# The normalisation of a recurrence's output: in a stage of its own, or inside the neighbourhood attention stage

### What does this kernel compute?

```python
    s_fin, ys = lax.scan(rwkv_step, s0.astype(f32), seq)
    ys = jnp.moveaxis(ys, 0, 1)
    o = ys[:, :, 0] + jnp.flip(ys[:, :, 1], 1)
    mu = jnp.mean(o, -1, keepdims=True)                    # over the 64 values of each of 4 heads
    var = jnp.mean(jnp.square(o - mu), -1, keepdims=True)
    o = ((o - mu) * lax.rsqrt(var + GN_EPS)).reshape(B, T, C) * P['rwkv_ln_w'][l] + P['rwkv_ln_b'][l]
    coef = jnp.sum(jnp.sum(r_h[:, :, None] * k_dh * P['rwkv_r_k'][l], -1, keepdims=True), 2)
    o = o + (coef * v_h).reshape(B, T, C)
...
    o_n = neighbourhood_attention(qn, kn, vn, k_ctx, v_ctx, P['na_rpb'][l]) * jax.nn.silu(g_n)
...
    y = x + gate * (jnp.concatenate([o_r, o_n, o_m], -1) @ P['w_out'][l])
```

### What does the change do?

The function of the scan output stage and its call are dropped. Its loads, sums and store move into the neighbourhood stage. GpSimd does the whole-tile passes (some in four parts), VectorE the sums over each head in four parts after steps 8 to 11 and 16 to 19, ScalarE the square root after step 21, VectorE the reciprocal after step 22. The bonus terms are loaded one after the other, on GpSimd's DMA queue, into the tile that is free by then.

```diff
@@ dropped
-def phase_scan_output(core, l):
...
@@ phase_neighbourhood
+        osum = sb("o_sum", [P, NT, D_RWKV])
+        other = sb("o_other", [P, NT, D_RWKV])
+        ln = sb("o_ln", [P, 2, D_RWKV])
+        mean = sb("o_mean", [P, NT * N_RWKV])
+        var = sb("o_var", [P, NT * N_RWKV])
+        gn_eps = sb("o_eps", [P, 1])
...
+        PARTS = 4
+        G = NT * N_RWKV // PARTS
+        MEAN_AT, VAR_AT, ROOT_AT, SCALE_AT = 8, 16, 21, 22
...
+                for i, t in enumerate((osum, other)):
+                    sp.dma_start(t[:, :, :], d["scan_tok"][i * TOK:(i + 1) * TOK, :].rearrange("(t p) c -> p t c", p=P)).then_inc(o_in, 16)
+                sp.dma_start(ln[:, :, :], d["rwkv_ln"][bass.ds(l, 1), :, :].rearrange("a i c -> a (i c)").broadcast_to([P, 2 * D_RWKV])
+                             .rearrange("p (i c) -> p i c", i=2)).then_inc(o_in, 16)
...
-                for hp in range(HP):
+                tt = nc.gpsimd.tensor_tensor
+
+                def tables(hp):
                     for e in range(2):
                         pool.wait_ge(bias_done, 4 * hp + 2 * e + 2)
                         nc.gpsimd.tensor_copy(blocks(hp % 2, e)[0:GRID, 0:8, :], bias[0:GRID, hp % 2, e, 3:11, :])
                         pool.drain()
                         nc.gpsimd.tensor_copy(blocks(hp % 2, e)[GRID:P, 1:9, :], bias[GRID:P, hp % 2, e, 4:12, :]).then_inc(table_done, 1)
                         pool.drain()
+
+                def rows(t, k):
+                    return by_row(t)[:, k * G:(k + 1) * G, :]
+
+                def spread(t, k):
+                    return t[:, k * G:(k + 1) * G].unsqueeze(2).broadcast_to([P, G, HD])
+
+                def load_bonus(i):
+                    pool.dma_start(other[:, :, :], d["bonus_tok"][i * TOK:(i + 1) * TOK, :].rearrange("(t p) c -> p t c", p=P)).then_inc(bonus_in, 16)
+
+                tables(0)
+                pool.wait_ge(o_in, 48)
+                for k in range(PARTS):
+                    tt(rows(osum, k), rows(osum, k), rows(other, k), ALU.add).then_inc(o_summed, 1)
+                tables(1)
+                for k in range(PARTS):
+                    pool.wait_ge(mean_done, k + 1)
+                    nc.gpsimd.tensor_scalar(mean[:, k * G:(k + 1) * G], mean[:, k * G:(k + 1) * G], 1.0 / HD, None, ALU.mult).then_inc(mean_scaled, 1)
+                    pool.wait_ge(mean_scaled, k + 1)
+                    tt(rows(osum, k), rows(osum, k), spread(mean, k), ALU.subtract).then_inc(o_centred, 1)
+                    pool.wait_ge(o_centred, k + 1)
+                    tt(rows(other, k), rows(osum, k), rows(osum, k), ALU.mult).then_inc(o_squared, 1)
+                pool.wait_ge(var_done, PARTS)
+                load_bonus(0)
+                tt(osum[:, :, :], osum[:, :, :], ln[:, 0, :].unsqueeze(1).broadcast_to([P, NT, D_RWKV]), ALU.mult).then_inc(o_centred, 1)
+                pool.wait_ge(o_centred, PARTS + 1)
+                pool.wait_ge(scale_done, 1)
+                for k in range(PARTS):
+                    last = tt(rows(osum, k), rows(osum, k), spread(mean, k), ALU.mult)
+                last.then_inc(o_centred, 1)
+                pool.wait_ge(o_centred, PARTS + 2)
+                for i in range(2):
+                    pool.wait_ge(bonus_in, 16 * (i + 1))
+                    tt(flat(osum), flat(osum), flat(other), ALU.add).then_inc(bonus_added, 1)
+                    pool.wait_ge(bonus_added, i + 1)
+                    if i == 0:
+                        load_bonus(1)
+                        tt(osum[:, :, :], osum[:, :, :], ln[:, 1, :].unsqueeze(1).broadcast_to([P, NT, D_RWKV]), ALU.add).then_inc(o_centred, 1)
+                        pool.wait_ge(o_centred, PARTS + 3)
+                pool.dma_start(d["mix_tok"][:, 0:D_RWKV].rearrange("(t p) c -> p t c", p=P), osum[:, :, :]).then_inc(o_sent, 16)
+                tables(2)
+                pool.wait_ge(o_sent, 16)
...
+                    if i == ROOT_AT:
+                        act.wait_ge(var_done, PARTS)
+                        nc.scalar.activation(var[:, :], var[:, :], ACT.Sqrt, scale=1.0 / HD, bias=gn_eps[:, :]).then_inc(root_done, 1)
...
+                nc.vector.memset(gn_eps[:, :], GN_EPS)
...
+                    if MEAN_AT <= i < MEAN_AT + PARTS:
+                        k = i - MEAN_AT
+                        dve.wait_ge(o_summed, k + 1)
+                        nc.vector.tensor_reduce(mean[:, k * G:(k + 1) * G], by_row(osum)[:, k * G:(k + 1) * G, :], AX, ALU.add).then_inc(mean_done, 1)
+                    if VAR_AT <= i < VAR_AT + PARTS:
+                        k = i - VAR_AT
+                        dve.wait_ge(o_squared, k + 1)
+                        nc.vector.tensor_reduce(var[:, k * G:(k + 1) * G], by_row(other)[:, k * G:(k + 1) * G, :], AX, ALU.add).then_inc(var_done, 1)
+                    if i == SCALE_AT:
+                        dve.wait_ge(root_done, 1)
+                        nc.vector.reciprocal(mean[:, :], var[:, :]).then_inc(scale_done, 1)
...
-            with core.phase():
-                phase_scan_output(core, l)
```

More of the change, by code:

```diff
@@ L1535, in phase_neighbourhood @@
         out_sent = [core.sem(f"n_out{i}_sent") for i in range(N_OUT)]
+        o_in, bonus_in, o_sent = (core.sem(f"o_{n}") for n in ("in", "bonus_in", "sent"))
+        o_summed, mean_done, mean_scaled, o_centred, o_squared, var_done, root_done, scale_done, bonus_added, o_ready = (
+            core.sem(f"o_{n}") for n in ("summed", "mean_done", "mean_scaled", "centred", "squared", "var_done", "root_done", "scale_done", "bonus_added", "ready"))
+        PARTS = 4
+        G = NT * N_RWKV // PARTS
+        MEAN_AT, VAR_AT, ROOT_AT, SCALE_AT = 8, 16, 21, 22
+        flat = lambda t: t[:, :, :].rearrange("p t c -> p (t c)")
+        by_row = lambda t: t[:, :, :].rearrange("p t (h c) -> p (t h) c", c=HD)
         def builds(i):
```

### Where does the old version spend its time?

One profiled execution on the slowest core, in us unless ns is written; L12 is line 12 of the kernel. 1 busy time (PEld: TensorE's weight loads), 2 busy tenths in 40 slices (PEclk: granted clock), 3 DMA queues, 4 the chain that ended last, 5 costly groups with the idle time before them and its releaser, 6 DMA issues. The chain is left out here.

```text
span 6684.1 us, 154882 instructions
## 1 busy us (share of the span) xinstructions
PE 5652.2 (85%) x66428; PEld 3479.4 (52%) x66428; DVE 3219.4 (48%) x7056; ACT 1854.2 (28%) x4224; POOL 704.2 (11%) x846
## 2 busy tenths in 40 slices
PE   5999995999397589997989999778866955999979
PEld 1444444888264345554434444368863633555544
DVE  0233334444565567775313333444446644777733
ACT  0111112333153234443111111133323522444411
POOL 0000002443100000000000000034321000000000
PEclk9999997999698789998999999889987977999989
DMA  7211113222301100002331111132221011000033
GB/s 255 82 51 49 56 43 90 84 77 64 102 13 27 43 20 12 13 12 83 138 134 49 56 49 47 62 91 78 80 91 48 13 40 38 12 14 12 11 130 119
DMA packets 346400, 416.23 MB, mean 62 GB/s; under 512 B 103638, under 2 KB 276694, under 8 KB 344718
## 3 DMA queue, kind: packets, MB, share of 16 engines
q1 hardware_dynamic: 321424, 336.72, 15.7%
q0 software_dynamic: 15504, 60.96, 2.9%
q10 hardware_dynamic: 8816, 8.96, 0.4%
HBM read 263.23 MB, written 143.33 MB: 61 GB/s over the span
## 5 line engine op out<-in xcount | busy, mean ns | idle before, releaser
L585 PE MATMUL a_ps_p<-a_w,a_hT 128*128 128x512 f32 (+1 forms) x3808 | 1605.7, 582 | 0.6 <-DVE a_hT L439 0.6
L585 PEld LDWEIGHTS a_ps_p<-a_w,a_hT 128*128 128x128 f32 x3808 | 721.8, 191 | 846.6 <-issue 819.7
L2226 PE MATMUL t_ps_s<-l_kT_all,t_qT 96*32 96x288 f32 x12288 | 886.0, 413 | 15.4 <-DMA t_qT<-mla_q 15.4
L2168 DVE CUSTOM_DVE_ANT_0 t_raw<-t_ps_s,t_zero 128x576 f32<-128x576 f32 x768 | 566.3, 737 | 322.2 <-PE t_ps_s L2226 309.5
L2146 ACT ACTIVATE t_raw<-t_raw,t_top 128x576 f32<-128x576 f32 x768 | 586.0, 764 | 16.8 <-issue 1.4
L2184 DVE STREAM_TRANSPOSE t_probsT<-t_raw 128x576 f32<-128x576 f32 x768 | 587.7, 766 | 0.1
L397 ACT ACTIVATE a_proj<-a_ps_p 128x512 f32<-128x512 f32 (+1 forms) x238 | 139.4, 586 | 1322.0 <-PE a_ps_p L585 1315.5
L2524 PE MATMUL e_ps_y<-e_w,e_mT 128*128 128x512 f32 x1088 | 477.4, 597 | 13.8 <-DMA e_w<-w_out 13.8
L2252 PE MATMUL t_ps_o<-t_probsT,l_v_all 128*64 128x128 f32 x6912 | 420.4, 276 | 77.7 <-DVE t_out L2194 77.7
L2226 PEld LDWEIGHTS t_ps_s<-l_kT_all,t_qT 96*32 96x32 f32 x12288 | 335.1, 110 | 285.1 <-issue 52.1
L2252 PEld LDWEIGHTS t_ps_o<-t_probsT,l_v_all 128*64 128x64 f32 x6912 | 377.8, 137 | 167.3 <-DVE t_probsT L2184 122.8
(11 more groups left out here) (295 smaller groups left out, 8436.5 us busy)
## 6 DMA issues: line engine op xcount, KB each, us to landing
s_feat<-conv_rwkv SPq DMA_DIRECT2D x68, 704.0 KB, 5.1
m_w<-w_mod SPq DMA_DIRECT2D x12, 2048.0 KB, 7.9
a_w<-w_in SPq DMA_DIRECT2D x12, 2048.0 KB, 18.8
conv_rwkv<-a_cv SPq DMA_DIRECT2D x34, 640.0 KB, 3.0
feat_attn<-a_fT SPq DMA_DIRECT2D x34, 576.0 KB, 3.5
a_x<-stream SPq DMA_DIRECT2D x34, 512.0 KB, 3.9
e_x<-stream POOLq DMA_DIRECT2D x34, 512.0 KB, 6.3
e_mix<-mix_tok SPq DMA_DIRECT2D x34, 512.0 KB, 5.6
```

The source lines that it names most:

```text
L585: mm = nc.tensor.matmul(ps_p[c % 4][:, 0:hi - lo], hT[:, k, :], w[:, k, lo:hi], start=(k == 0), stop=(k == KD - 1))
L2168: nc.vector.tensor_tensor_reduce(raw[:, u % N_RAW, j, :, :], ps_s[:, n % SLOTS, :, 0:HALF * W], zero[:, :, :], -1.0, 3.0e38, ALU.add, ALU. ...
L2226: mm = nc.tensor.matmul(ps_s[rows, n % SLOTS, a, 0:HALF * W], qT[:, t % 2, 2 * hp + e, j * W:(j + 1) * W], kT[:, a * HALF:(a + 1) * HALF, ...
```

### What were the times without the change?

| | before |
|---|---|
| time, median of 3 | 6680.09 us (6676.85 to 6686.16) |
| profiled execution, its own time | 6685.52 us |
| its span in the profile | 6684.1 us |
| mean granted TensorE clock, share of full speed | 0.931 |
| PE busy | 5652.2 us, 85% |
| DVE busy | 3219.4 us, 48% |
| ACT busy | 1854.2 us, 28% |
| POOL busy | 704.2 us, 11% |
| granted clock at 1660 to 1694 us (end of the scans) | 1.00 |
| granted clock at 1722 to 1774 us (scan output) | 0.50 |
| granted clock at 1774 to 1802 us (neighbourhood begins) | 0.50 |
| granted clock at 1802 to 1822 us | 0.87 |
| granted clock at 1882 to 1922 us (its loop) | 1.00 |

### What happened to the run time?

The edit saved 2.6% of the run time.

| | before | after |
|---|---|---|
| time, median of 4 | 6681.26 us (6676.85 to 6686.16) | 6504.00 us (6494.77 to 6508.53) |
| ratio to before, 95% interval | | 0.9744 (0.9733 to 0.9755) |
| profiled execution, its own time | 6685.52 us | 6508.53 us |
| its span | 6684.1 us | 6507.1 us |
| scan output stage, layers 1 and 2 | 88.4 and 88.1 us | none |

The kernel became 177.3 us faster; 6517 us had been predicted. A neighbourhood stage is counted here from its first load (`n_flip`) to the first memset of the stage behind it (`l_v_all`). The stage that was dropped had 176.5 us, and the stage that took over its work grew by 1.8 + 0.6 = 2.4 us. The loop, from its first copy `n_oT`<-`n_ps_o` to its last, grew by 0.55 us in each layer; nearly all the rest of layer 1, 1.1 us, came before the first copy.

The account below looks back on a forecast made before the run. The two stages run serially, so the dropped one is wholly on the path; in the loop TensorE and VectorE alternate, so inserted VectorE work mostly is too. 6680 - 176.5 + 14 = 6518 us; predicted 6517, range 6495 to 6550 us.

Parts of the forecast that it names:

- The serial stage is wholly saved: Separate scan output stage, run before the neighbourhood stage: dropping it with its barrier takes away 88.4 + 88.1 = 176.5 us.
- The eight quarter sums lie on the path and cost 7 us a layer: VectorE in the neighbourhood loop: eight quarter reductions of about 1.2 us, less some idle time, add 7 us a layer.
- The table loads cost 2 us a layer: ScalarE in the neighbourhood loop: loading Sqrt's table and Exp's again, 1.3 us each with slack beside them, adds 2 us.
- A warmer TensorE at the start gives 2 us a layer back: Neighbourhood stage's first pairs: TensorE no longer stands still for 90 us, so less runs at half clock, 2 us back.
- GpSimd's passes are hidden: Beside the neighbourhood loop: eight full passes, about 100 us of some 280, hidden; third pair's tables some 15 us early.
- The slower outcome: Neighbourhood loop: reciprocal or custom operation waits like L1288, 16 passes each stop VectorE 12.6 us; 6730 us, slower 0.02.
- That sums do not wait: VectorE's reductions in the neighbourhood loop should not wait for GpSimd's passes as L1288 (4.4 us) did; L1294 never stretched.

Follow-up runs that it names:

- the first four experiments: Changed kernel with: scan output stage put back, 6678.81 us; arithmetic left out, 6496.97; one more sum in 45 of 48 steps, 6519.51; four steps' sums in one, 6518.28.

### Why was the prediction right, and which of its terms was not?

The time came out at 6504 us, 13 us under the 6517 predicted, in the range and on the side that was forecast. It was right by its large term; the whole time, which differs by some 10 us either way between executions, could not have told a cost of 14 us from none. By steps:

- **The serial stage is wholly saved: right, and it is the main cause.** It was read as 88.4 + 88.1 = 176.5 us between the first loads of two stages; the measured gain is 177.3 us. With the stage put back in front, and the moved work kept, the kernel took 1.0001 times the time of before (0.9992 to 1.0011), and the restored stage measured 87.7 and 88.0 us.
- **The eight quarter sums lie on the path and cost 7 us a layer: wrong.** The prediction took each inserted 1.2 us, less the 0.59 us of idle time ahead of VectorE's next copy, for time on the path, because that copy waits so little. The idle gap of the engine is only part of what a step absorbs. The other part is the 0.74 us that lay between the end of that copy and the moment when TensorE, still busy with transposes, came to read it. So with a sum of 1.28 us in front the copy came about 0.5 us late and TensorE did not wait. That holds for six of the eight sums. The other two stand in steps where VectorE has 0.39 us more of its own work, and cost 0.27 us each. The loop grew by 0.55 us a layer, and with the arithmetic left out it was 0.55 us shorter again. One more sum in nearly every step was free where it stood alone away from the edges, cost about 0.27 us at the edges (the first two and last two query tiles of each 16), and about 1.1 us where it made two sums in a step; the four sums of a group put into one step made the stage 8 to 10 us longer a layer.
- **The table loads cost 2 us a layer: nothing measurable.** ScalarE's two loads of 1.28 us fall after step 21, where the starts of the loop's copies keep their distance from those of the kernel before to 0.1 us.
- **A warmer TensorE at the start gives 2 us a layer back: it gave nothing.** The first copy of the loop came 35.6 and 34.0 us after the stage's first load, against 34.5 and 34.0 before; in the experiments it took 34.3 to 35.4 us. TensorE still stood idle for 13.7 us while the stage's first loads landed, and the granted clock was 0.50 from 1700 to 1718 us, as it was at the start of that stage before the change.
- **GpSimd's passes are hidden: right.** They took some 72 us a layer and not 100, and end before the third pair's tables are due; the tables were ready 18.9 us ahead of their first use, where about 15 us had been expected.
- **The slower outcome, VectorE waiting for GpSimd's passes in the loop: rightly held unlikely, and it is a real mechanism.** The small reciprocal kept its 154 ns (153 to 157) and the custom operation its 1.02 us while passes ran. That sums do not wait had been read from the reduction L1294, which shows nothing of the kind: it began at 1754.65 us, when GpSimd's last pass had ended at 1750.03 us. The reduction L1286 shows it: it ran inside a pass, from 1726.88 us, and took the same 4.69 us. After the change the two sums that ran beside a pass took 1.28 us like the others. With one small tensor_scalar from SBUF to SBUF added in nearly every step, that one stretched from 0.19 to as much as 6.84 us and ended with the pass, and the stage grew by 21.1 and 24.4 us. The Trainium skill, page "SBUF — State Buffer", section "Who interferes with whom", says that a tensor_scalar can run in a mode that takes the ports shared with GpSimd, that whichever of the two engines issues first then holds them for the whole instruction while the other waits, and that tensor_reduce never takes part; this case's trace agrees, with 1.28 us for the sums and 6.81 us for the tensor_scalar.

The sums, the table loads and the warmer start made +14 us in the prediction; the stages show +2.4 us, of which the loops have 1.1 us. The last 3 us are in the rest of the program, whose length moved by 13 to 16 us between executions of the same code, and are not put down to the change.

### What carries over to other kernels?

A serial stage of elementwise work was worth its full length here, because it fitted into the gaps of a neighbouring loop that another engine paces. To price an insertion, add two times: the idle gap of the engine that gets it, and the time from the end of its next result to the moment when the pacing engine comes to read that result (here 0.59 + 0.74 = 1.3 us). Do so for the tightest of the steps that get a part, since steps at an edge held less than one sum, and spread the insertion so that no step exceeds it; bunching the same work made the two stages 18 us longer here. Before long GpSimd passes are put beside a loop, check its VectorE operations for forms that wait for GpSimd, as the tensor_scalar from SBUF to SBUF did here.

### What did the runs show of the hardware?

- With the sums of four steps in one, TensorE stood idle four times for 3.25 us inside a loop at full clock. Behind three of the stands the granted clock fell (to 0.71 and 0.73 over 6 us at the first, where a group of matmuls took 1.67 us instead of 1.30), which cost 1.6 to 2.6 us more; behind the fourth it stayed at 1.00. So one such stand cost 3.5 us, or 5 to 6 us with the clock. The Trainium skill, page "TensorE: Matmul & The Clock Gate", section "Why this matters for your kernels", advises against longer idle gaps of TensorE between bursts of matmuls; three of the four stands agree, and the fourth had no such price.
- VectorE's sums over one SBUF tile did not slow beside GpSimd: in the kernel with one more sum in nearly every step, 22 of its sums ran beside a GpSimd pass and none took over 1.29 us. A tensor_scalar of 0.19 us, begun inside a pass of 9.4 us, ended with the pass.
- The scans stage, with the same code, took 622.7 to 634.4 us in layer 1 from its first load to the next stage's, in the profiled executions of the kernel before, the changed kernel and the first four experiments. That spread is larger than all that the moved work costs, and only the length of a single stage or loop in the trace could tell the theories apart.
